# Routing tables built with TensorE rank sums and one number per slot, the per-layer gain moved into its gate weights, and the last stage's buffers laid out anew

## The edit

- Ranks: the running sums over tiles, done by VectorE on a copy of one matmul's result, become 31 more matmuls of one-matrices that add into the same PSUM; VectorE reads ranks and totals straight from PSUM.
- Slot tables: instead of two bf16 numbers per slot (row and tile-choice), one float32 number per slot goes through the one-hot matmuls; `yscr` rows are numbered 2 x token + choice.
- `g_ple` is multiplied into the gate weights by 8 VectorE operations once, and the last stage's scaling of each tile moves from VectorE to ScalarE with the row's scale alone.
- The last stage's tiles lie elsewhere: the residual's 16 (18 before) in the weight buffers of experts 28 to 30 and in gather buffers, the expert rows' 4 (3 before) in expert 31's buffers and the overflow weights.

```diff
@@ -587,7 +587,7 @@
...
-    cst_d = dt("cst", [P, 2 * P + 1], F32, kind="ExternalInput").ap()
+    cst_d = dt("cst", [P, 2 * P + 41], F32, kind="ExternalInput").ap()
@@ -632,7 +632,8 @@
...
-        cst = R.alloc(2 * P + 1, F32, cst_b)
+        cst = R.alloc(2 * P + 41, F32, cst_b)
+        tokv = cst[:, 2 * P + 1:2 * P + 33]; gple = cst[:, 2 * P + 33:2 * P + 41]
@@ -1121,12 +1122,11 @@
...
-        M1, M2, pos, gef, Ssl = c32(), c32(), c32(), c32(), c32()
+        M1, M2, gef, Ssl = c32(), c32(), c32(), c32()
...
-        Bet = R.alloc(NT * 32); Get = R.alloc(NT * 32); on512 = R.alloc(NT * 32)
-        Bet3 = Bet.rearrange("p (e t) -> p e t", e=32); Get3 = Get.rearrange("p (e t) -> p e t", e=32)
+        on512 = R.alloc(32)
...
-        base, nn, nbk, End, adj = [R.alloc(32) for _ in range(5)]
+        nbk, End, adj = [R.alloc(32) for _ in range(3)]
@@ -1134,11 +1134,11 @@
...
-        OHr = [R.alloc(4 * P, BF16).rearrange("p (j n) -> p j n", j=4) for _ in range(2)]
-        OHq = [R.alloc(8 * NB, BF16).rearrange("p (j n) -> p j n", j=4) for _ in range(2)]
+        OHr = [a.rearrange("p t e -> p (t e)").rearrange("p (j n) -> p j n", j=4) for a in (gef, Ssl)]
+        OHq = [R.alloc(4 * NB).rearrange("p (j n) -> p j n", j=4) for _ in range(2)]
...
-        p1T = R.alloc(NB); iT = R.alloc(NB); inv = R.alloc(NB); dsf = R.alloc(NB); iTi = R.alloc(NB, I32)
+        p1T = R.alloc(NB); inv = R.alloc(NB)
@@ -1192,32 +1192,32 @@
...
+        Msum3 = Msum.rearrange("p (t e) -> p t e", t=NT)
+
...
-            e.matmul(p6.ap, lhsT=utri, rhs=Msum, start=True, stop=True)
-            return e.matmul(p7.ap, lhsT=onesq, rhs=Msum, start=True, stop=True)
+            e.matmul(p6.ap, lhsT=utri, rhs=Msum, start=True, stop=False)
+            for t in range(NT):
+                ins = e.matmul(p7[:, 0:32], lhsT=onesq, rhs=Msum3[:, t, :], start=(t == 0), stop=(t == NT - 1))
+            for t in range(NT - 1):
+                m = NT - 1 - t
+                ins = e.matmul(p6[:, (t + 1) * 32:512].rearrange("p (t e) -> p t e", e=32), lhsT=onesq,
+                               rhs=Msum3[:, t:t + 1, :].to_broadcast([P, m, 32]), start=False, stop=(t == NT - 2))
+            return ins
...
-        dv(lambda e: e.tensor_copy(Bet3, p7.ap.rearrange("p (t e) -> p e t", t=NT)), extra=[p7])
-        dv(lambda e: e.tensor_tensor_scan(Get, on512, Bet, 0.0, ALU.mult, ALU.add))
-        dv(lambda e: e.tensor_tensor(base, Get3[:, :, 0], Bet3[:, :, 0], ALU.subtract))
-        dv(lambda e: e.tensor_tensor(nn, Get3[:, :, NT - 1], base, ALU.subtract))
-        dv(lambda e: e.tensor_tensor(Get, Get, Bet, ALU.subtract))
-        dv(lambda e: e.tensor_tensor(Get3, Get3, base.unsqueeze(2).to_broadcast([P, 32, NT]), ALU.subtract))
-        dv(lambda e: e.tensor_tensor(pos, p6.ap.rearrange("p (t e) -> p t e", t=NT),
-                                     Get.rearrange("p (e t) -> p t e", e=32), ALU.add), extra=[p6])
-        dv(lambda e: e.tensor_tensor(cmp1, nn.unsqueeze(2).to_broadcast([P, 32, 7]),
-                                     thr.unsqueeze(1).to_broadcast([P, 32, 7]), ALU.is_gt))
+        dv(lambda e: e.tensor_tensor(cmp1, p7[:, 0:32].unsqueeze(2).to_broadcast([P, 32, 7]),
+                                     thr.unsqueeze(1).to_broadcast([P, 32, 7]), ALU.is_gt), extra=[p7])
...
-        dv(lambda e: e.tensor_tensor_scan(End, on512[:, 0:32], nbk, 0.0, ALU.mult, ALU.add))
+        dv(lambda e: e.tensor_tensor_scan(End, on512, nbk, 0.0, ALU.mult, ALU.add))
...
-        dv(lambda e: e.tensor_scalar(gef, pos, float(CAP), None, ALU.is_ge))
-        dv(lambda e: e.tensor_tensor(gef, gef, bcm(adj, 32), ALU.mult))
-        dv(lambda e: e.tensor_tensor(Ssl, pos, bcm(e256, 32), ALU.add))
+        p63 = lambda: p6.ap.rearrange("p (t e) -> p t e", t=NT)
+        dv(lambda e: e.scalar_tensor_tensor(gef, p63(), float(CAP), bcm(adj, 32), ALU.is_ge, ALU.mult), extra=[p6])
+        dv(lambda e: e.tensor_tensor(Ssl, p63(), bcm(e256, 32), ALU.add), extra=[p6])
@@ -1236,29 +1236,21 @@
...
-            S.op("dve", lambda e, z=z: e.tensor_scalar(OHq[z][:, :, 0:NB], OHm[z], pc1, None, ALU.mult),
-                 reads=[OHm_b[z], cst_b], writes=[OH_b[z]])
-            S.op("dve", lambda e, z=z, lo=lo: e.tensor_tensor(OHq[z][:, :, NB:2 * NB], OHm[z], bg(iota[:, lo:lo + 4], NB), ALU.mult),
+            S.op("dve", lambda e, z=z, lo=lo: e.tensor_tensor(OHq[z], OHm[z], bg(tokv[:, lo:lo + 4], NB), ALU.mult),
...
-                    ins = e.matmul(p5[:, 0:2 * NB], lhsT=OHr[z][:, j, :], rhs=OHq[z][:, j, :], start=(g == 0 and j == 0),
+                    ins = e.matmul(p5[:, 0:NB], lhsT=OHr[z][:, j, :], rhs=OHq[z][:, j, :], start=(g == 0 and j == 0),
...
-        dv(lambda e: e.tensor_copy(iT, p5[:, NB:2 * NB]), extra=[p5])
-        dv(lambda e: e.tensor_scalar(inv, p1T, 0.0, 16384.0, ALU.is_equal, ALU.mult))
+        dv(lambda e: e.tensor_scalar(inv, p1T, 0.0, 32768.0, ALU.is_equal, ALU.mult))
...
-        dv(lambda e: e.tensor_copy(iTi, iT))
-        dv(lambda e: e.tensor_scalar(iTi, iTi, 1, None, ALU.arith_shift_right))
-        dv(lambda e: e.tensor_copy(dsf, iTi))
-        dv(lambda e: e.scalar_tensor_tensor(dsf, dsf, float(P), inv, ALU.mult, ALU.add))
-        S.op("dve", lambda e: e.tensor_copy(gidx, dsf), reads=[rtb], writes=[ix_b])
-        dv(lambda e: e.scalar_tensor_tensor(dsf, iT, float(P), inv, ALU.mult, ALU.add))
-        S.op("dve", lambda e: e.tensor_copy(didx, dsf), reads=[rtb, ix_b], writes=[ix_b])
+        S.op("dve", lambda e: e.tensor_copy(didx, inv), reads=[rtb], writes=[ix_b])
+        S.op("dve", lambda e: e.tensor_scalar(gidx, didx, 1, None, ALU.arith_shift_right), reads=[ix_b], writes=[ix_b])
@@ -1434,22 +1426,25 @@
...
-
-        S.dma("sp", gbc[:], gains_d[2:3, :].partition_broadcast(P), writes=[gbc_b], kb=512)
+        for c in range(8):
+            S.op("dve", lambda e, c=c: e.tensor_scalar(Wpg[:, c, :], Wpg[:, c, :], gple[:, c:c + 1], None, ALU.mult),
+                 reads=[Wpg_b, cst_b], writes=[Wpg_b])
+
...
-        TY = R.pool(S, "ty", 2048, 3)
-        tx_off = R.off; R.off += 10240
-        assert R.off <= tail_off
...
-        R.off = tx_off
-        TXa = [(R.off + 1024 * i, R.off + 1024 * (i + 1)) for i in range(10)] + [(tail_end + 1024 * i, tail_end + 1024 * (i + 1)) for i in range(8)]
+        W0 = lambda k, i: off0 + k * 4 * 2048 + i * 2048
+        TXa = [(W0(k, i) + 1024 * z, W0(k, i) + 1024 * (z + 1)) for i in range(3) for k in range(2) for z in range(2)]
+        TXa += [(tail_end + 1024 * i, tail_end + 1024 * (i + 1)) for i in range(4)]
...
+        wov_off = disp_off - 6144
+        TYa = [(W0(0, 3), W0(0, 3) + 2048), (W0(1, 3), W0(1, 3) + 2048), (wov_off, wov_off + 2048), (wov_off + 2048, wov_off + 4096)]
+        TY = S.pool("ty", [Rt[:, lo:hi] for lo, hi in TYa], TYa)
@@ -1477,7 +1472,7 @@
...
-                                                                 in_=y_d[ot * 2 * P:(ot + 1) * 2 * P, :].rearrange("(k p) d -> p k d", k=2)),
+                                                                 in_=y_d[ot * 2 * P:(ot + 1) * 2 * P, :].rearrange("(p k) d -> p k d", k=2)),
@@ -1490,8 +1485,8 @@
...
-                S.op("dve", lambda e, x=x, ss=ss, h3=h3, q=q: e.scalar_tensor_tensor(h3.ap, x.ap, ss[:, 16 + q:17 + q], gbc[:], ALU.mult, ALU.mult),
-                     reads=[x, ss, gbc_b], writes=[h3])
+                S.op("act", lambda e, x=x, ss=ss, h3=h3, q=q: e.activation(h3.ap, x.ap, AF.Copy, scale=ss[:, 16 + q:17 + q]),
+                     reads=[x, ss], writes=[h3])
@@ -1549,7 +1544,9 @@
...
-                                               (ar[:, None] < ar[None, :]).astype(np.float32), ar[:, None] + 1.0], axis=1))
+                                               (ar[:, None] < ar[None, :]).astype(np.float32), ar[:, None] + 1.0,
+                                               (np.arange(2 * NT) // 2 * 2 * P + np.arange(2 * NT) % 2).astype(np.float32)[None, :]
+                                               + 2.0 * ar[:, None] + 1.0, f(inp["g_ple"])[0].reshape(8, P).T], axis=1))
```

## The computation

```python
g_prob = softmax(t @ w_rg + b_rg); g_top_p, g_top = top_k(g_prob, 1)       # group, of 4
e_prob = softmax((t @ w_re + b_re)[group g_top]); e_top_p, e_top = top_k(e_prob, 2)   # 2 of its 8 experts
w_tok = g_top_p * e_top_p / sum(e_top_p)
x = x + sum over the 2 chosen experts of w_tok * (silu(t @ w_gate) * (t @ w_up)) @ w_down
gate = sigmoid(rmsnorm(x, g_ple) @ w_ple_gate)
x = x + gate * (p @ w_ple_proj)
return rmsnorm(x, g_final)
```

## The kernel as it stood

| | us |
|---|---|
| time, median of 3 runs | 1473.58 (1471.18 to 1474.04) |
| profiled execution: its own time | 1483.52 |
| its span on the slowest core (core 0) | 1481.9 |
| spans of the 8 cores | 1437.9 to 1481.9 |
| busy: PE, VectorE, ScalarE, GpSimd | 1117.1, 731.3, 728.3, 489.2 |
| four windows of 20 us from 1360 to 1440, busy in all: PE, VectorE, ScalarE, GpSimd | 67.1, 77.8, 49.3, 50.3 |

### One profiled run, no edit

One profiled execution on the slowest core, in us unless ns is written; L12 is line 12 of the kernel. 1 busy time (PEld: TensorE's weight loads), 2 busy tenths in 40 slices (PEclk: granted clock), 3 DMA queues, 4 the chain that ended last, 5 costly groups with the idle time before them and its releaser, 6 DMA issues.

```text
span 1481.9 us, 24750 instructions; the slowest of 8 cores (1437.9 to 1481.9 us)
## 1 busy us (share of the span) xinstructions
PE 1117.1 (75%) x7772; PEld 718.8 (49%) x7772; DVE 731.3 (49%) x1283; ACT 728.3 (49%) x1376; POOL 489.2 (33%) x576
## 2 busy tenths in 40 slices
PE   2546679989989887047789979989698896942882
PEld 1212235555555545035566757667476665621431
DVE  4899886777768964741122212212121121117993
ACT  4898987877867973012233333323233232313652
POOL 3222222322213332023243424434333452211673
PEclk9766757867769988558899989999899998975996
DMA  9999996763605923309999999999879899478422
GB/s 237 214 174 110 109 109 100 150 93 102 120 8 86 149 95 122 147 21 194 182 222 206 178 207 211 205 206 203 195 159 215 191 188 180 135 233 323 148 114 115
DMA packets 71967, 235.44 MB, mean 159 GB/s; under 512 B 23447, under 2 KB 30359, under 8 KB 55712
## 3 DMA queue, kind: packets, MB, share of 16 engines
q0 software_dynamic: 43984, 134.60, 55.3%
q1 hardware_dynamic: 27856, 99.25, 19.9%
HBM read 415.98 MB, written 101.71 MB: 349 GB/s over the span
## 4 chain that ended last, share of the span: by engine, by line
PE 46%; DMA 20%; DVE 10%; issue 10%; ACT 7%; POOL 4%; SPq 1%; DVEq 0%; ACTq 0%; POOLq 0%
PE ps L1377 14%; DMA sb_R<-h2scr,sb_R 12%; PE ps L1349 8%; PE ps L966 4%; DMA sb_R<-w_pp 3%; PE ps L750 2%; PE ps L840 2%; PE ps L1003 2%; PE ps L1332 2%; DMA sb_R<-xin 1%; PE ps L902 1%; DMA sb_R<-yscr 1%; DMA sb_R<-wall,sb_R 1%; PE ps L1517 1%; PE ps L903 1%
## 5 line engine op out<-in xcount | busy, mean ns | idle before, releaser
L1377 PE MATMUL ps<-sb_R 128*128 128x256 bf16 x3008 | 346.9, 277 | 6.6 <-DMA sb_R<-wall,sb_R 4.9
L1377 PEld LDWEIGHTS ps<-sb_R 128*128 128x128 bf16 x3008 | 297.9, 99 | 56.7 <-issue 8.1
L1359 POOL DMA_INDIRECT yscr<-sb_R x94 | 94.6, 1007 | 364.1 <-DVE sb_R L1356 345.6
L1382 DVE TENSOR_TENSOR sb_R<-sb_R,ps 128x512 bf16<-128x512 f32 x94 | 64.7, 688 | 301.8 <-PE ps L1377 271.0
L1335 ACT COPY sb_R<-ps 128x1024 bf16<-128x1024 bf16 x94 | 95.1, 1012 | 190.4 <-PE ps L1332 184.6
L1349 PE MATMUL ps<-sb_R 128*128 128x512 bf16 x752 | 184.9, 401 | 0.8 <-DVE sb_R L1356 0.2
L1356 DVE COPY sb_R<-ps 128x512 f32<-128x512 f32 x94 | 65.0, 692 | 232.4 <-PE ps L1349 149.7
L1381 ACT ACTIVATE sb_R<-ps 128x512 f32<-128x512 f32 x94 | 56.1, 597 | 228.7 <-PE ps L1377 228.6
L1303 POOL DMA_INDIRECT sb_R<-h2scr,sb_R x94 | 97.7, 1039 | 92.1 <-DVE sb_R L1262 63.6
L1349 PEld LDWEIGHTS ps<-sb_R 128*128 128x128 bf16 x752 | 74.9, 103 | 90.8 <-issue 22.7
L1332 PE MATMUL ps<-sb_id,sb_R 128*128 128x128 bf16 x752 | 57.8, 236 | 64.3 <-DMA sb_R<-h2scr,sb_R 63.8
(11 more groups left out here) (247 smaller groups left out, 2104.9 us busy)
## 6 DMA issues: line engine op xcount, KB each, us to landing
sb_R<-wall POOLq DMA_DIRECT2D x66, 1024.0 KB, 22.4
wbf<-wall POOLq DMA_DIRECT2D x30, 1024.0 KB, 43.9
sb_R<-wbf SPq DMA_DIRECT2D x30, 1024.0 KB, 12.5
sb_R<-xin SPq DMA_DIRECT2D x32, 512.0 KB, 18.8
sb_R<-yscr SPq DMA_DIRECT2D x16, 1024.0 KB, 6.7
xscr<-sb_R SPq DMA_DIRECT2D x16, 512.0 KB, 3.7
sb_R<-xscr SPq DMA_DIRECT2D x16, 512.0 KB, 12.8
out<-sb_R SPq DMA_DIRECT2D x16, 512.0 KB, 2.7
```

Source lines behind the costliest of these rows:

```text
L1359: return e.indirect_dma_start(y_d, bass.IndirectOffsetOnAxis(ap=didx[:, blk:blk + 1], axis=0), y.ap, None, bounds_check=breg(e, 2 * T_OWN ...
L1377: ins = e.matmul(pv[:, q * N:(q + 1) * N], lhsT=w_[:, c, f * P:(f + 1) * P], rhs=hT_[:, c, 0:N], start=(c == 0), stop=(c == 7))
L1382: S.op("dve", lambda e: e.tensor_tensor(hid[s % 2][:, fp * 2:fp * 2 + 2, 0:N], sgs[fp][:, 0:2 * N].rearrange("p (q t) -> p q t", q=2), pu. ...
```

## On the chip

Change in run time: -1.7%.

The kernel took 1446.68 us (median) against 1473.01 us beside it: 26.3 us less, a ratio of 0.9825 with a 95% interval of 0.9808 to 0.9842. Run once more on another chip the ratio was 0.9803 (0.9776 to 0.983). The profiled execution took 1447.09 us, its span on the slowest core, core 4, is 1445.4 us; before, the slowest was core 0.

A forecast was written before the change was run, and what follows sets the result against it. Bound by chains of waits through VectorE and transfers, not expert products: routing 7 + residual buffers 11 + scaling 15 - gate weights 2 = 31 us off 1473.6, so 1442.5 us, 1425 to 1460 in 8 of 10 cases.

The forecast's parts named there:

- Residual buffers: Into the last stage: buffers freed earlier let the residual's 8 MB load during the last expert steps; gain about 11 us.
- the first expert rows would land in 3 to 6.7 us: Start of last stage: 1 MB of expert rows alone lands in 3 to 6.7 us, against 15.01 before.
- Scaling moved to ScalarE: Last stage: 25.9 us of scaling leave VectorE for ScalarE, and additions wait less for expert rows; 15 us counted.
- 15 of the 26 us: Last stage: VectorE, ScalarE and TensorE all stand near 90 us for 16 tiles, so only 15 us counted.
- Routing: Routing, 593 to 650 us: VectorE loses about 6 plus 5 us, against added matmul time; net gain 7 us.
- mostly beside VectorE: Routing: the dearer float32 one-hot matmuls run mostly while VectorE works; no separate size given.
- eight scalings of 0.43: Routing: the one-hot product's second scaling, 0.43 us, goes eight times; with half a dozen small conversions, 5 us gained.
- The extra rank matmuls: Routing: 31 further matmuls behind the 0.59 us one cost perhaps 4 us.
- Gate weights: The gain's 8 multiplications add about 4 us to idle VectorE but wait for late weights; 2 us lost.
- The way to the other side: Multiplications stall expert steps until gate weights land, and the last stage loses overlap: near 1480 us; slower chance 0.04.
- The last stage's new order: Last stage, second half of the slower case: its new order loses its overlap as well; no separate size.

## Looking back

### Why the prediction was right, and where its sizes were off

The kernel became faster because the residual's loads no longer wait for the last expert. With old buffers these 8 MB start only after expert 31's gate and up products, about 8 us before the last scatter, and fill the transfers just when that scatter and the first expert rows need them; with the new ones they start 27 to 29 us before it, and pass mostly during the last expert steps. The time from the last scatter to the first addition of expert rows fell from 22.8 to 9.3 us, over half of the 26.3 us. Putting the old buffers back alone in the new kernel made it 22.8 us again; the new buffers alone in the old kernel made it 8.9, and that kernel took 1450.5 us against 1466.2. The rest comes from the scaling that left VectorE (9.2 us) and from routing (2.8 us).

The forecast was 1442.5 us, 31 us less; 1446.68 was measured, inside its range. That it came so near is in part luck: two terms were too high, by 10.0 us together, and two too low, by some 4. Its terms:

- **Residual buffers: 11 us counted, 13.5 measured.** The mechanism was right, and so was the estimate that the first expert rows would land in 3 to 6.7 us: the first load took 6.0 us (median of the cores; 5.3 to 6.6), where it had taken 14.0. Only the later ones of the four that start together took longer, 13.19 us for the last on the slowest core. What the sum left out is the last scatter, behind which that load stands: the load was issued 2.8 us after the scatter's issue (median) rather than 8.6. Both kernels moved about 360 GB/s where transfers were full (363 after, while the residual loaded; 361 before, in the wait for expert rows). On this the Trainium skill's page "DMA: Bandwidth & Descriptors", section "Issuing engines are not separate DMA queues", says that transfers from any engine end on the same 16 engines and interleave. The trace agrees: the last scatter, issued by GpSimd, landed in 5.75 us rather than 8.22 on the slowest cores when the loads issued by SP had moved away.
- **Scaling moved to ScalarE: 15 us counted, 9.2 measured.** With it put back alone, first addition to last final norm took 128.9 us again, and on one chip the kernel 7.7 us longer (1440.24 against 1432.57). The step that was mis-sized is the overlap: 15 of the 26 us were to reach the end. VectorE's four large groups fell from 117.3 to 89.9 us of work, 27 us. But its waits in the stretch, the first for expert rows left out, rose from 15.0 to 31.7 us: for ScalarE and TensorE in the gate products (4.3 to 15.1) and for GpSimd's row scales before the final norms (8.2 to 14.0). These sums are from the slowest core of each trace. VectorE, ScalarE and TensorE all had near 90 us of work in a stretch of 120, and the likely reading is that groups of four tiles in order wait for each other; no run changed that order, so this is argued and not shown.
- **Routing: 7 us counted, 2.8 measured.** VectorE did lose 10.0 us of work (43.0 to 33.0). The step that failed is that the float32 one-hot matmuls run "mostly beside VectorE". The eight rounds of comparisons and matmuls, counted as a gain of about 3.4 us (eight scalings of 0.43), took 22.7 us instead of 20.1; the ranks before them became 3.0 us shorter and the conversions behind them 2.3. TensorE's granted clock averaged 0.53 in this stretch, so it stood nearly all the time at the 1.2 GHz level. A float32 product of 94 columns took two matmuls of 427 ns and two weight loads of 330 ns, against 351 and 127 for 188 bf16 columns. So VectorE waited 5.6 us for its one-hot buffers where it had waited 0.5. With two bf16 numbers per slot put back the stretch took 52.5 us rather than 53.7, with 4.4 us more VectorE work. The extra rank matmuls cost a wait of 4.5 us against 1.3, near the 4 that were counted. The Trainium skill's page "TensorE: Matmul & The Clock Gate", section "Weight-path perf modes — Fast Weight Load (FWL) and DoubleRow", says that the fast weight load is off for FP32 inputs. The trace agrees in that float32 weights took 330 ns to load and bf16 weights 127, at granted clocks of 0.53 and 0.50; that the fast load makes this difference no run here shows.
- **Gate weights: 2 us lost counted, at most about 0.6 seen.** The 8 multiplications wait for the late weights in the middle of the expert steps, as feared. But TensorE waits there for the other embedding weights, from the same queue, in either kernel (8.3 to 11.4 us before, 8.9 to 10.6 after on seven cores). On the eighth, the slowest, it waited 11.5 us and a multiplication ended the wait, some 0.6 us after those weights had landed. On one chip the expert steps took 654.1 us with the multiplications and 655.0 without.
- **The way to the other side,** expert steps that stand until the gate weights land, did occur in kind, but hid behind that older wait of 8.3 to 11.4 us. The last stage's new order, the other half of it, cost new waits too (15.0 to 31.7 us, above), but fewer than the work it saved.

### What to carry to other kernels

When one stage's input waits for a buffer, ask which of the older buffers comes free first, not only whether there are enough: the same loads, started 27 us and more before the last scatter instead of 8, beside matmuls, took 13.5 us off the seam between the stages. Work taken from a busy engine is worth only what its successors can take up; count the new waits, not the removed operations. A matmul that replaces small vector operations must be costed in the type and at the clock of the stretch in which it will stand.

### What had not been expected of the hardware

GpSimd's additions of 128x512 float32, which the change does not touch, took 1755 ns on average before and 1576 after. The old buffers put back left them at 1569; the scaling put back on VectorE made them 1782. So they take longer with VectorE's scaling in the stage than without it, and moving that scaling to ScalarE made GpSimd's 32 additions 5.6 us shorter in sum (55.5 to 49.9).

A VectorE operation of 128x512 that reads ranks straight from PSUM took 0.69 us, no more than one from SBUF (0.69); the 1.01 us of the old one that read PSUM beside a transposed table was thus not the price of PSUM alone. That the transposed table makes the difference no run shows.
